# Delta rule: decay masks behind the levels, a weight subtract inside the fifth level

### What does this kernel compute?

```python
h = _rms(x, P['norm_g'][0]) * (1.0 + sc1) + sh1
qkv_pre, z, b, a, q_nsa, kv_nsa, g_nsa, g_merge = _split(h @ P['w_in'], IN_SIZES)
...
for i in range(1, CONV_W):                       # short causal convolution, then silu
    conv = conv + xp[:, i:i + T] * conv_w[i]
...
decay = jnp.exp(jnp.where(incl, gc[..., :, None] - gc[..., None, :], -jnp.inf))
kb = kc * bc[..., None]
lower = jnp.where(idx[:, None] > idx[None, :], jnp.einsum('nbhcd,nbhsd->nbhcs', kb, kc) * decay, 0.0)
sol = lax.linalg.triangular_solve(lower, rhs, left_side=True, lower=True, unit_diagonal=True)
qk = jnp.einsum('nbhcd,nbhsd->nbhcs', qc, kc) * decay
def step(S, xs):
    v_new = u_i - jnp.einsum('bhcd,bhde->bhce', w_i, S)
    ...
```

### What does the change do?

GpSimd's `mask_decays` for the next head moves from behind the mask of the fifth level to behind the last level, with a wait for the last Z. On VectorE the subtract of the fifth unit (number 4, an extra block) moves from the end of the sixth level into the fifth, before the third convolution step of k; the fourth step takes its place at the end of the sixth.

```diff
                     p.tensor_tensor(Lm[i % 2][:], W[:], each(consts[:, K_LEV + i * P:K_LEV + (i + 1) * P], PAIRS),
                                     ALU.mult).then_inc(Lm_ready, 1)
-                    if more and i == 4:
-                        mask_decays(h1)
                 p.wait_ge(z_ready, h1 + START)
                 p.tensor_copy(st["z_s"][:, :, bass.ds(h, 1)], zs[:, TP:T].unsqueeze(2)).then_inc(z_kept, 1)
                 if more:
+                    p.wait_ge(Z_ready, NL * h1 + START)
+                    mask_decays(h1)
                     keep_tails(h1, 0)
...
-                    if more and i in (3, 4):
-                        convolve(h1, 1, 2 * i - 6)
-                        convolve(h1, 1, 2 * i - 5)
+                    if more and i == 3:
+                        convolve(h1, 1, 0)
+                        convolve(h1, 1, 1)
+                    if more and i == 4:
+                        split_low(h1, 4)
+                        convolve(h1, 1, 2)
                     if more and i == NL - 1:
-                        split_low(h1, 4)
+                        convolve(h1, 1, 3)
```

### What does the profiler show before the change?

The page is one execution under the profiler, slowest core; times in us unless marked ns, Lnnn a source line. Parts: engine busy times, 40 slices in busy tenths (PEclk is TensorE's granted clock), DMA queues, the critical chain, the costliest instruction groups (busy, mean ns, idle before and its releaser), DMA issues. The chain is left out here.

```text
span 1673.6 us, 27622 instructions
## 1 busy us (share of the span) xinstructions
PE 1518.7 (91%) x11083; PEld 1368.1 (82%) x11083; DVE 817.9 (49%) x1525; ACT 518.1 (31%) x884; POOL 270.9 (16%) x307
## 2 busy tenths in 40 slices
PE   3999999999999989696799899899988999999996
PEld 2599999999999977486556556599978999999995
DVE  1146667667666635433346346254455444443224
ACT  3244333433433322000144234243343222222222
POOL 0003123122222203000235355300011000000000
PEclk9989999999999989787699999999989999999997
DMA  6523440341242263693332534463221333223211
GB/s 189 151 70 80 114 118 22 114 120 58 76 120 91 93 167 97 174 302 111 101 101 95 167 118 139 139 229 99 76 76 51 99 113 101 77 77 104 77 63 51
DMA packets 237593, 185.00 MB, mean 111 GB/s; under 512 B 8938, under 2 KB 229763, under 8 KB 237277
## 3 DMA queue, kind: packets, MB, share of 16 engines
q1 hardware_dynamic: 215982, 168.51, 33.5%
q10 hardware_dynamic: 21488, 14.79, 2.9%
HBM read 168.81 MB, written 23.04 MB: 115 GB/s over the span
## 5 line engine op out<-in xcount | busy, mean ns | idle before, releaser
L772 PE MATMUL dn_pg<-proj_xh,dn_wh 128*128 128x260 f32 x960 | 202.4, 292 | 13.2 <-DVE dn_wl L1113 13.2
L772 PE MATMUL dn_pg<-proj_xl,dn_wh 128*128 128x260 f32 x960 | 198.9, 289 | 0.0
L772 PE MATMUL dn_pg<-proj_xh,dn_wl 128*128 128x260 f32 x960 | 198.9, 289 | 0.0
L772 PEld LDWEIGHTS dn_pg<-proj_xh,dn_wh 128*128 128x128 f32 x960 | 148.3, 190 | 14.9 <-DVE dn_wl L1113 14.9
L2580 PE MATMUL ff_ps<-ff_xh,mixers_ff_wh 128*128 128x266 f32 x704 | 145.9, 289 | 12.3 <-DVE ff_xl L2718 7.9
L772 PEld LDWEIGHTS dn_pg<-proj_xh,dn_wl 128*128 128x128 f32 x960 | 148.4, 190 | 0.0
L772 PEld LDWEIGHTS dn_pg<-proj_xl,dn_wh 128*128 128x128 f32 x960 | 148.3, 190 | 0.0
L2580 PE MATMUL ff_ps<-ff_xh,mixers_ff_wl 128*128 128x266 f32 x704 | 145.4, 288 | 0.0
L2580 PE MATMUL ff_ps<-ff_xl,mixers_ff_wh 128*128 128x266 f32 x704 | 144.7, 287 | 0.0
L2580 PEld LDWEIGHTS ff_ps<-ff_xh,mixers_ff_wh 128*128 128x128 f32 x704 | 111.5, 191 | 13.5 <-DVE ff_xl L2718 8.6
L2580 PEld LDWEIGHTS ff_ps<-ff_xh,mixers_ff_wl 128*128 128x128 f32 x704 | 111.1, 191 | 0.0
(11 more groups left out here) (519 smaller groups left out, 3154.8 us busy)
## 6 DMA issues: line engine op xcount, KB each, us to landing
all_ring<-in_w_gu SPq DMA_DIRECT2D x44, 512.0 KB, 5.1
all_ring<-in_w_in SPq DMA_DIRECT2D x32, 512.0 KB, 8.2
att_ada<-in_w_ada SPq DMA_DIRECT2D x16, 1024.0 KB, 5.4
dn_xs<-in_w_in SPq DMA_DIRECT2D x24, 512.0 KB, 4.0
ff_deep<-in_w_down SPq DMA_DIRECT2D x7, 1408.0 KB, 6.1
fr_ada<-in_w_ada SPq DMA_DIRECT2D x8, 1024.0 KB, 8.8
all_ring<-in_cache_sel_kv SPq DMA_DIRECT2D x64, 128.0 KB, 2.2
all_ring<-in_cache_win_kv SPq DMA_DIRECT2D x16, 512.0 KB, 6.8
```

The source lines that it names most:

```text
L772: last = pe.matmul(pg[:, j, c, 0:HALF], w[:, j, k, :], x[:, k, c * HALF:(c + 1) * HALF], start=(k == 0 and term == 0), stop=(k == KD - 1 a ...
```

### What were the times without the change?

| | us |
|---|---|
| time, median of 3 | 1683.86 (1682.12 to 1686.56) |
| profiled execution, its time | 1675.46 |
| its span | 1673.6 |
| TensorE busy in the span | 1518.7 (91%) |
| stretch 252 to 310 us (58 us): TensorE, VectorE, ScalarE, GpSimd busy | 55.33, 39.32, 21.25, 14.31 |
| one convolution step on VectorE | 0.75 + 0.22 |

### Did it help?

The kernel now needs 1.5% less time.

| | before | after |
|---|---|---|
| time, median of 4 runs each, us | 1682.99 (1678.43 to 1686.56) | 1653.69 (1651.89 to 1658.62) |
| ratio, 95% interval | | 0.9845 (0.9811 to 0.9879) |
| span of the profiled execution, us | 1673.6 | 1652.7 |
| start of VectorE's last product of heads 1, 7 and 8, us | 196.07, 555.86, 604.29 | 193.04, 534.13, 582.40 |
| one head, mean of heads 2 to 7, us | 59.97 | 56.85 |

The kernel is 1.55% faster: by the ratio 26 us, with an interval of 20 to 32. The forecast was 15 us. In the pair of traces the whole gain lies in the delta rule, whose last head ends 21.9 us earlier; what follows it took 1.0 us more. Seven of the eight heads can gain, those that project a next head.

The account below looks back on a forecast made before the run. TensorE was taken to set the pace of the delta rule, its remaining idle time being two waits. 9.9 + 6.4 = 16.3 us, less 1.3, gave 15 us off 1683.9: 1669 us, range 1664 to 1677.

Parts of the forecast that it names:

- two stalls: TensorE's idle waits in the delta rule: 9.9 us in seven for a weight block's low half, 6.4 in six for E.
- the mask holds VectorE's E: In the head shown, GpSimd's first decay mask holds E 1.48 us instead of 0.42; about 1.05 us a head goes.
- the step that summed the stalls: TensorE's idle in the delta rule: 9.9 + 6.4 = 16.3 us, less 1.3, gives 15 us gained.
- the 1.3 us given back: Behind the levels: moved masks start beside MT, the solution's last halves; some 1 to 2 us in all go back.
- The way to a slower time that the prediction named: Behind the levels: GpSimd first, MT's halves each wait 1.27 us; 19 us lost against 16 won, 1687 us; slower 0.03.
- the 0.7 that I had expected: Masks alone: second mask holds the fifth unit's subtract; TensorE waits about 0.7 us a head longer, 5 to 6 us left.

### Why was the prediction wrong: the mechanism held, the sum of the stalls was too small?

The main cause of the faster time is that TensorE, which sets the pace of the delta rule, no longer waits in a head: the head fell from 59.97 to 56.85 us, seven times, 21.9 us of a measured 26 us (interval 20 to 32). The forecast was a gain of 15 us, to 1669 us with a range of 1664 to 1677, and the time was 1653.7. The heads explain 6.9 us of the miss; they alone would have led to about 1662 us, just below the range. Most of the rest, by which the medians differ more than the heads (29.3 against 21.9 us), stays open.

**Right: two stalls, each removed by one part of the change.** The prediction let TensorE wait for E, held by GpSimd's masks, and for the low half of the fifth unit's weight block, which VectorE subtracted too late. With the masks moved alone the head lost 1.40 us and the weight block's wait stayed (1.54 us); with the subtract moved alone it lost 1.61 and the wait for E stayed (1.07 us). Both together took 3.12 off, so the parts, 3.01, nearly add up.

**Right: the mask holds VectorE's E.** E is the triangular part that VectorE makes for the next level and that TensorE then multiplies with. With the masks free to start in the fifth level, behind all of GpSimd's factors for the levels, E took 1.41 us there instead of 0.42, TensorE waited 0.76 us for it, and the head was 0.99 us longer. The Trainium skill, SBUF — State Buffer, section "Who interferes with whom", says that a VectorE instruction with two SBUF inputs contends with a GpSimd instruction that reads SBUF, and that one with at most one SBUF input (outside the two-port modes) does not; the trace agrees, with E at 1.41 to 1.48 us beside a mask and OT, with one input in PSUM, at 0.41.

**Wrong: the step that summed the stalls.** The prediction added the idle times that the trace lists before TensorE's instructions, 9.9 us for the weight block and 6.4 for E, and took off 1.3 for harm to MT, the masked result behind the levels. It gave no price to a third delay, which has no idle time listed. Start times of the same instructions show it. TensorE's timeline before, from the transposes of the fourth level (`dn_C`, then the product with E, `dn_D`) to the first projection (`dn_pg`) of the fifth unit:

```profile
279.36 0.38 PE L826 MATMUL dn_C<-all_consts,dn_Z 128*128 128x128 f32 x2
280.82 0.68 PE L831 MATMUL dn_D<-dn_E,dn_Lm 128*128 128x128 f32 x4 [1.07 <-DVE dn_E L1208]
...
283.95 0.40 PE L772 MATMUL dn_pg<-proj_xh,dn_wl 128*128 128x260 f32 x2
284.28 0.44 PE L826 MATMUL dn_C<-all_consts,dn_Z 128*128 128x128 f32 x2
284.84 0.68 PE L831 MATMUL dn_D<-dn_E,dn_Lm 128*128 128x128 f32 x4
...
291.71 0.38 PE L845 MATMUL dn_C<-all_consts,dn_Z 128*128 128x128 f32 x2
291.85 0.48 PE L772 MATMUL dn_pg<-proj_xh,dn_wl 128*128 128x260 f32 x2
293.74 0.51 PE L772 MATMUL dn_pg<-proj_xh,dn_wh 128*128 128x260 f32 x2 [1.41 <-DVE dn_wl L1113]
```

The same instructions in the kernel after:

```profile
273.22 0.38 PE L826 MATMUL dn_C<-all_consts,dn_Z 128*128 128x128 f32 x2
273.61 0.68 PE L831 MATMUL dn_D<-dn_E,dn_Lm 128*128 128x128 f32 x4
...
276.74 0.40 PE L772 MATMUL dn_pg<-proj_xh,dn_wl 128*128 128x260 f32 x2
276.98 0.38 PE L826 MATMUL dn_C<-all_consts,dn_Z 128*128 128x128 f32 x2
277.20 0.61 PE L831 MATMUL dn_D<-dn_E,dn_Lm 128*128 128x128 f32 x4
...
284.01 0.38 PE L845 MATMUL dn_C<-all_consts,dn_Z 128*128 128x128 f32 x2
284.14 0.48 PE L772 MATMUL dn_pg<-proj_xh,dn_wl 128*128 128x260 f32 x2
284.46 0.40 PE L772 MATMUL dn_pg<-proj_xh,dn_wh 128*128 128x260 f32 x2
```

From start to start, before less after:

| | before | after | saved, us | listed as idle |
|---|---|---|---|---|
| fourth level: transposes to product with E | 1.46 | 0.39 | 1.07 | 1.07 |
| fifth level: last projection to product with E | 0.89 | 0.46 | 0.43 | none |
| fifth unit: last projection before it to its first | 1.89 | 0.32 | 1.57 | 1.41 |
| sum | | | 3.07 | 2.48 |

Seven times 3.07 is 21.5 us, against 21.9 measured. The middle row has no idle time listed before its instructions: the transposes at 284.28 start before the modelled end of the projection in front of them (283.95 + 0.40). In the trace the delay comes from VectorE being late. GpSimd, then VectorE, in the kernel before:

```profile
280.47 1.34 POOL L1070 TENSOR_TENSOR dn_e<-dn_e,all_consts 128x512 f32<-128x512 f32 x1
...
280.93 1.96 DVE L1113 TENSOR_TENSOR dn_wl<-dn_xs,dn_wh 128x1024 fp32r<-128x1024 f32 x1
...
284.26 0.43 DVE L1208 TENSOR_TENSOR dn_E<-dn_Z,dn_tri 128x256 f32<-128x256 f32 x1
```

The second mask held the fourth unit's subtract (1.96 us instead of 1.22), which pushed Z and E of the fifth level back; E ended at 284.69, and TensorE's product with it started at 284.84. Moving the masks alone bears this out: the head lost 1.40 us, more than the 1.07 listed as idle at E, though the wait for the weight block grew by 0.13. Of the 6.5 us between 15.0 and 21.5, this row is 3.0 (7 x 0.43), the part of the third row that was not listed 1.1 (7 x 0.16), a seventh head, whose wait is listed under Z instead of E, 1.1, and the 1.3 that was taken off for MT the rest.

**Wrong: the 1.3 us given back.** The prediction let the moved masks cost 1 to 2 us at MT. MT's first half started 0.05 us ahead of the mask and took 0.42 us, its second half reads PSUM and took 0.42 us beside the mask, and TensorE went on without a wait in the head shown. What the masks now hold is a convolution step that nobody waits for at once. The way to a slower time that the prediction named, a mask that starts first and holds MT, did not happen.

**Open: the last 4 us.** The stages behind the delta rule took 1069.3 us before and 1070.3 after in the two traces, so no gain shows there. Over the traces of all six kernels the same stretch took 1067.4 to 1076.7 us, so it varies by more than the 4 us in question. The timed runs differ by a little more than the heads, and where the change was timed again they list a mean granted clock of 0.9410 with it against 0.9394 without; span times clock differs by 21.1 us, which is the heads within 0.8. The interval of the gain, 20 to 32 us, also holds the heads' 21.9 alone. Why the clock was a little higher, and whether by the change, was not settled.

### What carries over to other kernels?

Price a stall of TensorE by the distance between the starts of two instructions, beside the same pair where nothing is late, not by the listed idle time: here the idle times gave 2.48 us a head and the starts 3.07. Where one instruction of VectorE is slow beside GpSimd, price also what it pushes back in the next step. Put GpSimd's large instructions where VectorE's work next to them is either PSUM-fed or not waited for.

### What did the runs show of the hardware?

A row of GpSimd instructions does not shut VectorE out as a whole. With the masks moved alone, a subtract that started during the first mask went in between the two, as their times read: it took 1.35 us instead of 1.22, and the second mask 2.14 us instead of the 1.34 of a head of the kernel before. One head of the kernel before has the same picture: the fourth unit's subtract started during the first mask and took 1.50 us, and the second mask 2.15. So leaving the subtract beside the masks cost 0.13 us a head and not the 0.7 that I had expected.

The granted clock differs from execution to execution of one program: the mean of a run lay between 0.936 and 0.944 in 17 runs of the kernel before, with times of 1683.9 to 1672.5 us at these two ends. A single pair of runs can hide or double a gain of half a per cent (8 us) here.
